# MLA queries in one product of 128 weight columns, and keys and values amid the heads

## The edit

The 128 weight columns of a head now go through one product, whose output has nope on partitions 0 to 63, rope on 64 to 95 and turned rope on 96 to 127 of one bank; the late tokens' product goes to bank 2 or 3. VectorE reads the turned rope from partitions 96 to 127 and writes to 64 to 95. The keys of two heads come from one product of 128 weight columns, and ScalarE copies its upper half down to partitions 0 to 63. After each head's queries TensorE makes one such key product (heads 0 to 3) or one value product (heads 4 to 7), in banks 4 and 5; the absorbed queries move to banks 6 and 7. The wait for all rotated queries moves from ahead of the keys to ahead of the first scores.

```diff
 # TensorE
-            for h in range(MH):
-                b = 3 * (h % 2)
+            def latent_queries(h):
                 if h >= 2:
                     pe.wait_ge(mq_nope, h - 1)
                     pe.wait_ge(mq_rope, h - 1)
                 for k in range(2):
-                    on = dict(start=(k == 0), stop=(k == 1))
-                    mm(ps[0:96, b, :], w_uq[:, k, h, 0:96], zT[:, :, k, :], **on)
-                    mm(ps[64:96, b + 1, :], w_uq[:, k, h, 96:P], zT[:, :, k, :], **on)
+                    mm(ps[:, h % 2, :], w_uq[:, k, h, :], zT[:, :, k, :], start=(k == 0), stop=(k == 1))
                 for k in range(2):
-                    mm(ps[0:96, b + 2, 0:P], w_uq[:, k, h, 0:96], zS[:, k, :], start=(k == 0), stop=(k == 1))
-                for k in range(2):
-                    last = mm(ps[64:96, b + 2, P:2 * P], w_uq[:, k, h, 96:P], zS[:, k, :],
-                              start=(k == 0), stop=(k == 1))
+                    last = mm(late_query_cols(h), w_uq[:, k, h, :], zS[:, k, :], start=(k == 0), stop=(k == 1))
                 last.then_inc(mq_done, 1)
+
+            def latent_keys(u):
+                if u >= 2:
+                    pe.wait_ge(mk_copied, u - 1)
+                if u < 4:
+                    mm(ps[:, 4 + u % 2], w_uk[:, 2 * u:2 * u + 2].rearrange("p h c -> p (h c)"), zT[:, :, 2, :],
+                       start=True, stop=True).then_inc(mk_done, 1)
+                else:
+                    mm(ps[:, 4 + u % 2], zT[:, u - 4, 2, :], w_uv[:], start=True, stop=True).then_inc(mk_done, 1)
+
+            for h in range(MH):
+                latent_queries(h)
+                latent_keys(h)
+            pe.wait_ge(tr_copied, 10)
             pe.wait_ge(mq_nope, MH)
-            pe.wait_ge(mq_rope, MH)
-            for u in range(12):
-                if u >= 4:
-                    pe.wait_ge(mk_copied, u - 3)
-                if u < 8:
-                    mm(ps[0:NOPE, u % 4], w_uk[:, u], zT[:, :, 2, :], start=True, stop=True).then_inc(mk_done, 1)
-                else:
-                    mm(ps[:, u % 4], zT[:, u - 8, 2, :], w_uv[:], start=True, stop=True).then_inc(mk_done, 1)
...
 # ScalarE
-            for u in range(12):
-                act.wait_ge(mk_done, u + 1)
-                bank = ps[:, u % 4]
-                if u < 8:
-                    A(kmT[0:NOPE, u], bank[0:NOPE], ACT.Copy).then_inc(mk_copied, 1)
+                act.wait_ge(mk_done, h + 1)
+                bank = ps[:, 4 + h % 2]
+                if h < 4:
+                    A(kmT[0:NOPE, 2 * h], bank[0:NOPE], ACT.Copy)
+                    A(kmT[0:NOPE, 2 * h + 1], bank[NOPE:P], ACT.Copy).then_inc(mk_copied, 1)
                 else:
-                    A(vm[:, u - 8], bank, ACT.Copy).then_inc(mk_copied, 1)
+                    A(vm[:, h - 4], bank, ACT.Copy).then_inc(mk_copied, 1)
...
 # VectorE
-                V.tensor_tensor(t2, ps[rr, b + 1], c_rope[rr, 1, 0:SEQ], ALU.mult)
+                V.tensor_tensor(t2, ps[turned, h % 2], c_rope[turned, 1, 0:SEQ], ALU.mult)
...
 # TensorE, ahead of the first scores
-                    pe.wait_ge(mk_copied, 12)
+                    pe.wait_ge(mk_copied, MH)
+                    pe.wait_ge(mq_rope, MH)
```

More of the change, by code:

```diff
@@ L348, in probabilities, with late_query_cols @@
             return prob[:, (2 * n + x) % 6] if n < FIRST else probS[:, x]
+        def late_query_cols(h):
+            return ps[:, 2 + h % 2, 0:P]
         def out_banks(t):
@@ L841, in _ @@
             for h in range(MH):
-                b = 3 * (h % 2)
                 act.wait_ge(mq_done, h + 1)
-                A(qm[0:NOPE, :, h, :], ps[0:NOPE, b].rearrange("p (t k) -> p t k", t=TP), ACT.Copy, scale=MLA_SCALE)
-                A(qmS[0:NOPE, h], ps[0:NOPE, b + 2, 0:P], ACT.Copy, scale=MLA_SCALE).then_inc(mq_nope, 1)
-            for u in range(12):
-                act.wait_ge(mk_done, u + 1)
-                bank = ps[:, u % 4]
-                if u < 8:
-                    A(kmT[0:NOPE, u], bank[0:NOPE], ACT.Copy).then_inc(mk_copied, 1)
+                A(qm[0:NOPE, :, h, :], ps[0:NOPE, h % 2].rearrange("p (t k) -> p t k", t=TP), ACT.Copy, scale=MLA_SCALE)
+                A(qmS[0:NOPE, h], late_query_cols(h)[0:NOPE], ACT.Copy, scale=MLA_SCALE).then_inc(mq_nope, 1)
+                act.wait_ge(mk_done, h + 1)
[3 more added lines that the diff above has]
+                    A(kmT[0:NOPE, 2 * h + 1], bank[NOPE:P], ACT.Copy).then_inc(mk_copied, 1)
                 else:
-                    A(vm[:, u - 8], bank, ACT.Copy).then_inc(mk_copied, 1)
+                    A(vm[:, h - 4], bank, ACT.Copy).then_inc(mk_copied, 1)
             for q in range(2):
@@ L857, in _ @@
                 A(qps[:, :, 4 * q:4 * q + 4, :].rearrange("p b h q -> p h b q"),
-                  ps[:, 4 + q].rearrange("p (h b q) -> p h b q", h=4, b=DB), ACT.Copy).then_inc(qs_ready, 1)
+                  ps[:, 6 + q].rearrange("p (h b q) -> p h b q", h=4, b=DB), ACT.Copy).then_inc(qs_ready, 1)
             act.wait_ge(mq_rope, MH)
@@ L1099, in _ @@
                 for k in range(2):
-                    on = dict(start=(k == 0), stop=(k == 1))
-                    mm(ps[0:96, b, :], w_uq[:, k, h, 0:96], zT[:, :, k, :], **on)
-                    mm(ps[64:96, b + 1, :], w_uq[:, k, h, 96:P], zT[:, :, k, :], **on)
+                    mm(ps[:, h % 2, :], w_uq[:, k, h, :], zT[:, :, k, :], start=(k == 0), stop=(k == 1))
                 for k in range(2):
-                    mm(ps[0:96, b + 2, 0:P], w_uq[:, k, h, 0:96], zS[:, k, :], start=(k == 0), stop=(k == 1))
-                for k in range(2):
-                    last = mm(ps[64:96, b + 2, P:2 * P], w_uq[:, k, h, 96:P], zS[:, k, :],
-                              start=(k == 0), stop=(k == 1))
+                    last = mm(late_query_cols(h), w_uq[:, k, h, :], zS[:, k, :], start=(k == 0), stop=(k == 1))
                 last.then_inc(mq_done, 1)
-            pe.wait_ge(mq_nope, MH)
-            pe.wait_ge(mq_rope, MH)
-            for u in range(12):
-                if u >= 4:
-                    pe.wait_ge(mk_copied, u - 3)
-                if u < 8:
-                    mm(ps[0:NOPE, u % 4], w_uk[:, u], zT[:, :, 2, :], start=True, stop=True).then_inc(mk_done, 1)
-                else:
-                    mm(ps[:, u % 4], zT[:, u - 8, 2, :], w_uv[:], start=True, stop=True).then_inc(mk_done, 1)
+            def latent_keys(u):
[10 more added lines that the diff above has]
+            pe.wait_ge(tr_copied, 10)
+            pe.wait_ge(mq_nope, MH)
             for h in range(MH):
-                last = mm(ps[:, 4 + h // 4, (h % 4) * P:(h % 4 + 1) * P], w_ukT[0:NOPE, h], qmS[0:NOPE, h],
+                last = mm(ps[:, 6 + h // 4, (h % 4) * P:(h % 4 + 1) * P], w_ukT[0:NOPE, h], qmS[0:NOPE, h],
                           start=True, stop=True)
@@ L1512, in _ @@
             V.tensor_copy(nc3[64:64 + FH], rest).then_inc(nc_ready, 1)
-            rr = slice(64, 96)
+            rr, turned = slice(64, 96), slice(96, P)
             for h in range(MH):
-                b = 3 * (h % 2)
                 dve.wait_ge(mq_done, h + 1)
                 t1, t2 = prob[rr, 2], prob[rr, 3]
-                V.tensor_tensor(t1, ps[rr, b], c_rope[rr, 0, 0:SEQ], ALU.mult)
-                V.tensor_tensor(t2, ps[rr, b + 1], c_rope[rr, 1, 0:SEQ], ALU.mult)
-                V.tensor_tensor(probT[rr, 0, 0, 0:P], ps[rr, b + 2, 0:P], c_rope[rr, 0, SEQ:NT], ALU.mult)
-                link(V.tensor_tensor(probT[rr, 0, 1, 0:P], ps[rr, b + 2, P:2 * P], c_rope[rr, 1, SEQ:NT], ALU.mult))
+                V.tensor_tensor(t1, ps[rr, h % 2], c_rope[rr, 0, 0:SEQ], ALU.mult)
+                V.tensor_tensor(t2, ps[turned, h % 2], c_rope[turned, 1, 0:SEQ], ALU.mult)
+                V.tensor_tensor(probT[rr, 0, 0, 0:P], late_query_cols(h)[rr], c_rope[rr, 0, SEQ:NT], ALU.mult)
+                link(V.tensor_tensor(probT[rr, 0, 1, 0:P], late_query_cols(h)[turned], c_rope[turned, 1, SEQ:NT], ALU.mult))
                 V.tensor_tensor(qm[rr, :, h, :], t1.rearrange("p (t k) -> p t k", t=TP),
```

## The computation

```python
cq  = _rmsnorm(z[..., OFF_CQ:OFF_CKV], g_q)                     # rank 256
q   = (cq @ w_uq).reshape(B, S, MLA_HEADS, 64 + 32)             # nope 64 | rope 32
q   = concatenate([q[..., :64], _rope(q[..., 64:], pos)], -1)   # x1*cos - x2*sin, x1*sin + x2*cos
ckv = _rmsnorm(z[..., OFF_CKV:OFF_KR], g_kv)                    # rank 128
kv  = (ckv_all @ w_ukv).reshape(B, L, MLA_HEADS, 64 + 64)       # key nope 64 | value 64
mk  = concatenate([kv[..., :64], krope shared by the heads], -1)
mo  = softmax(q @ mk.T * scale, masked) @ kv[..., 64:]
```

## Baseline

| | before |
|---|---|
| time, median of 3 runs | 1869.71 us (1869.4 to 1872.02) |
| span of the profiled execution | 1867.9 us |
| PE busy | 1775.8 us (95%) |
| DVE busy | 1550.2 us (83%) |
| ACT busy | 747.6 us (40%) |
| POOL busy | 1078.3 us (58%) |
| share of the ending chain on PE | 71% |
| line 1402 on that chain (expert loop) | 18% |

### Profiler output for the unedited kernel

How to read it: one execution, slowest core, us unless ns; L and a number is a source line. 1 busy time by engine, 2 the same in 40 slices (tenths; PEclk the granted TensorE clock), 3 DMA queues, 4 the chain that set the end, 5 groups by cost and what they waited for, 6 DMA issues and landing times.

```text
span 1867.9 us, 27782 instructions
## 1 busy us (share of the span) xinstructions
PE 1775.8 (95%) x8965; PEld 1428.1 (76%) x8965; DVE 1550.2 (83%) x3236; ACT 747.6 (40%) x1204; POOL 1078.3 (58%) x773
## 2 busy tenths in 40 slices
PE   6999899999879998988999999999999999999998
PEld 4884455566538787857889888888888888889887
DVE  5215463268898799878999999999999999999999
ACT  4312563133315544433443444344434443443443
POOL 0004000004536477547888788888888888888883
PEclk8999999999999999989999999999999999999999
DMA  7120303234214546559999999999999999999997
GB/s 258 45 66 2 135 1 129 82 107 141 76 61 157 183 156 221 175 212 416 417 417 418 416 408 400 418 413 398 418 417 418 417 417 417 418 416 417 416 417 300
DMA packets 173613, 523.84 MB, mean 280 GB/s; under 512 B 18640, under 2 KB 56592, under 8 KB 169456
## 3 DMA queue, kind: packets, MB, share of 16 engines
q0 software_dynamic: 73728, 268.47, 35.6%
q1 hardware_dynamic: 75056, 229.43, 31.9%
q10 hardware_dynamic: 24768, 25.17, 3.9%
HBM read 489.01 MB, written 33.98 MB: 280 GB/s over the span
## 4 chain that ended last, share of the span: by engine, by line
PE 71%; DVE 15%; ACT 6%; issue 5%; DMA 2%; DVEq 0%; ACTq 0%; SPq 0%
PE ps L1402 18%; PE ps L1422 7%; PE ps L1424 7%; PE ps L1423 7%; PE ps L1271 6%; PE ps L1375 4%; PE ps L1318 4%; DVE ubuf L1809 4%; PE ps L1240 2%; PE ps L1074 2%; PE ps L1075 2%; PE ps L1076 2%; DVE x2Y L1830 1%; DVE x2Y L1834 1%; DVE ul L1446 1%
## 5 line engine op out<-in xcount | busy, mean ns | idle before, releaser
L693 POOL DMA_INDIRECT ubuf<-in_peer_u,ix x256 | 415.9, 1625 | 112.4 <-issue 100.4
L693 POOL DMA_INDIRECT vbuf<-in_peer_v,ix x256 | 406.5, 1588 | 78.0 <-issue 77.7
L1422 PE MATMUL ps<-hh,uh 128*128 128x384 f32 x896 | 305.1, 341 | 9.3 <-DVE ul L1446 9.3
L1424 PE MATMUL ps<-hh,ul 128*128 128x384 f32 x896 | 302.9, 338 | 0.0
L1809 DVE SCALAR_TENSOR_TENSOR ubuf<-ubuf,h2Y 128x1024 f32<-128x1024 f32 x256 | 302.2, 1215 | 0.3 <-DMA ubuf<-in_peer_u,ix 0.3
L1423 PE MATMUL ps<-hl,uh 128*128 128x384 f32 x896 | 301.6, 337 | 0.0
L1402 PE MATMUL ps<-vh,acth 128*128 128x512 f32 x768 | 241.7, 396 | 6.7 <-DVE actl L1446 6.7
L1402 PE MATMUL ps<-vl,acth 128*128 128x512 f32 x768 | 241.9, 396 | 0.0
L1402 PE MATMUL ps<-vh,actl 128*128 128x512 f32 x768 | 240.9, 395 | 0.0
L1422 PEld LDWEIGHTS ps<-hh,uh 128*128 128x128 f32 x896 | 169.6, 189 | 20.6 <-issue 16.4
L1423 PEld LDWEIGHTS ps<-hl,uh 128*128 128x128 f32 x896 | 168.7, 188 | 4.3
(11 more groups left out here) (361 smaller groups left out, 2949.6 us busy)
## 6 DMA issues: line engine op xcount, KB each, us to landing
vb<-in_peer_v SPq DMA_DIRECT2D x129, 512.0 KB, 6.6
ub<-in_peer_uT SPq DMA_DIRECT2D x113, 512.0 KB, 7.0
gbuf<-gate_matrix SPq DMA_DIRECT2D x68, 384.0 KB, 8.3
gate_matrix<-stage ACTq DMA_DIRECT2D x12, 2048.0 KB, 8.2
wpqX<-in_wpq SPq DMA_DIRECT2D x8, 1024.0 KB, 5.0
wpqY<-in_wpq SPq DMA_DIRECT2D x8, 1024.0 KB, 5.9
ua<-in_peer_uT SPq DMA_DIRECT2D x16, 512.0 KB, 4.6
w_oX<-in_w_o SPq DMA_DIRECT2D x4, 1024.0 KB, 7.9
```

Source lines behind the costliest of these rows:

```text
L693: nc.gpsimd.indirect_dma_start(out=dst[slot][:, e, :], out_offset=None, in_=t_in[table], in_offset=bass.IndirectOffsetOnAxis(ix[:, group, ...
L1422: mm(ps[:, 6 + slot, 0:NTD], uh[slot][:, k], hh[:, k], start=(k == 0), stop=False)
L1424: last = mm(ps[:, 6 + slot, 0:NTD], ul[s][:, k], hh[:, k], start=False, stop=(k == KD - 1))
```

## On the chip

Faster: a run takes 1.3% less time than it did.

| | before | after |
|---|---|---|
| time, median | 1869.56 us (1867.32 to 1872.02, 4 runs) | 1845.55 us (1844.08 to 1846.27, 4 runs) |
| span of the profiled execution | 1867.9 us | 1844.1 us |
| PE busy | 1775.8 us | 1750.1 us |
| DVE busy | 1550.2 us | 1554.1 us |
| PE matmul instructions | 8965 | 8893 |

The kernel became 24.0 us faster: a ratio of 0.9872, with an interval of 0.986 to 0.9885. Three of the four times before are those on record ahead of the change (1869.4, 1869.71 and 1872.02 us). "Before" and "after" are the kernel before the change and the changed kernel throughout.

What follows compares the result with a forecast made beforehand. The prediction took TensorE to set the pace around the change. Savings of 20.2 us (queries), 4.7 (keys) and 2.9 (rotation wait), less 0.9 coming back, made 26.9 us: 1842.8 us, range 1838.5 to 1848.

Steps and rivals of the forecast that it cites:

- a product of 128 weight columns costs no more than one of 96: Query products in the head loop: the 128-column product at the 96-column price saves 2.53 us a head, 20.2 us for eight.
- Each product for the keys of two heads: Key products: eight took 8.75 us; four remain at 0.91 to 1.09 us each, 4.7 us less.
- The term for what comes back: Head loop: TensorE's slot becomes 3.6 us, but VectorE's late first rotation and a GpSimd-stretched one give back 0.9 us.
- the late start of VectorE: First rotation: begins only at 156.86, ends near 159.5, while TensorE wants the bank for its third head at 159.0.
- the rotation that GpSimd stretches: VectorE's rotation in the head loop, stretched by GpSimd to 2.84 us, may cost some tenths more.
- the saved time reaches the end: Behind the head loop: all 26.9 us lie on the chain that sets the end; nothing later is tied to absolute time.
- The way to end slower: Rotation from partitions 96-127 to 64-95 takes several times longer, VectorE's slot exceeds 7.4 us, end near 1876 us; slower: chance 0.02.

## Review

### Why the prediction was right, and which of its terms were off

The forecast was 1842.8 us, in a range of 1838.5 to 1848; the kernel took 1845.55 us, 24.0 us less than before, where 26.9 were forecast. The main cause is the one it named: TensorE set the pace where MLA queries, keys and values are made, and the change took products from it. From the first query product to the last value product the stage went from 56.6 to 31.8 us. The pieces, by the two traces: eight heads' query products from 41.4 to 17.3 us (24.1 less); keys and values from 12.4 to 6.9 us (5.5 less); the wait of 2.9 us ahead of the keys gone; against that two new waits of 5.6 us, 1.65 us of half clock behind the second, and 0.4 us of small gaps.

Point by point:

- That a product of 128 weight columns costs no more than one of 96 was right, but the term was mis-sized. The forecast took the price of the narrow products as it stood and left 2.64 us of query products per head; they took 2.16 us. The narrow ones had carried a cost that was not theirs: each change between 96 weight columns from partition 0 and 32 from partition 64. With only the order of the products changed in the kernel before, so that two such changes per head were left of six, a head went from 5.17 to 4.60 us, 0.14 us for each change, and the kernel took 1866.74 us instead of 1869.8. The Trainium skill, TensorEngine Tiling (Array Packing), Key Properties, says that changing the tiling mode drains the engine; the 0.14 us agree with that.
- Each product for the keys of two heads was put at 1.0 us, the middle of 0.91 and 1.09, and the value products at the 0.91 us that they took before; all took 0.86 us. The 1.09 us is the mean of the eight key products before, 8.75 us together, and they held 1.9 us of half clock behind the 2.9 us wait; at full clock they, too, took 0.86 us each. Of the 5.5 us that keys and values lost, 3.4 us are the four products that went, 1.9 us that half clock, and 0.2 us came off the value products, which before followed products of 64 weight columns. Together with the point above that made the change 4.7 us better than forecast.
- The term for what comes back, 0.9 us, was the step that failed. It was 7.25 us: 2.06 us of waiting for the first rotation, 3.54 us for the second, and 1.65 us of half clock. The forecast saw both sources, the late start of VectorE and the rotation that GpSimd stretches, but reckoned with a slot of 3.6 us, so that TensorE arrived later than it did at 3.02, and called the second a matter of tenths. In the trace of before, that stretched step (2.84 us instead of 0.68) cost nothing, because TensorE was busy for 5.17 us a head. With GpSimd's mask multiplication made a 4 by 4 multiplication and a copy the step fell from 3.73 to 0.28 us, the second wait vanished and the kernel took 1840.6 us. With the eight operations for the decay rows, which VectorE does ahead of its first rotation, left out as well, the stage took 25.0 us, against 24.2 us for its products, and the kernel 1839.33 us.
- The granted clock was left out of the sum. Before the change one stretch of it stood at the keys and cost 1.9 us; that one went. Behind the new 3.54 us wait TensorE ran at 1.2 GHz (granted clock 0.50), and the first scores did as well, four passes in 3.48 us; that gave back another 1.3 us.
- That the saved time reaches the end was right: the output projection began 23.4 us earlier, and the whole span was 23.8 us shorter.
- The way to end slower, a rotation several times longer because it reads partitions 96 to 127 and writes 64 to 95, did not come: a rotation took 2.93 us instead of 2.62. Each of its steps now began when the one ahead had ended (0.70 us apart for steps of 0.69 us); before they began 0.61 us apart.

What of the 24.0 us belongs to which half is settled by undoing each. With the one wide query product alone the kernel saved 9.7 us: VectorE's 2.95 us per head then paced the loop, TensorE waited ahead of five of the eight heads, and keys and values still stood behind it. With the keys and values amid the heads alone it saved 7.4 us. The missing 6.9 us (24.0 - 9.7 - 7.4) come from putting them together. By the traces nearly all of it is of two kinds. With the queries alone TensorE waited 10.8 us for rotations in this stage, and the keys' place among the heads alone takes off the 2.9 us that it waited before; both together should leave 7.9 us, and 5.6 us were left: 2.3 us less, since the key and value products run in time that TensorE would otherwise wait. And the half clock among the query products cost about 5.7 us with the queries alone, but 1.65 us in the whole change, 4.1 us less. Queries alone kept the loop busy until 186.3 us; queries, keys and values together were done at 183.4.

The forecast thus landed in its range partly by luck. It missed 4.7 us of gain (3.9 us at the queries, 0.8 us at keys and values) and 8.0 us of cost (6.35 us in what comes back, 0.4 us of gaps, 1.3 us at the scores); 26.9 + 4.7 - 8.0 is 23.6 us, near the 24.0 us measured.

### What to carry to other kernels

When the bounding engine gets faster, look at every long step of its neighbours again: a rotation that GpSimd held for some microseconds cost nothing beside slots of 5.2 us, and 3.5 us of waiting beside slots of 3.0. Fill the slots that the next engine now paces with work that has to be done anyway; here the whole was worth 6.9 us more than its two halves, about 2.3 us of it by the waits and 4.1 us by the half clock behind them. And compare the passes of one product in different surroundings before taking its mean as its price: 0.43 us among its like, 0.49 to 0.52 us between products of another shape.

### What the runs showed of the hardware

- A change between a product of 96 weight columns that lands on partitions 0 to 95 and one of 32 that lands on 64 to 95 costs 0.14 us (5.17 to 4.60 us a head with four changes fewer). The weights of the next product are not loaded ahead there: in the kernel before a load of 32 columns began at 173.29 us and its product at 173.30, while between like products, in the changed kernel, the load began 0.43 us ahead (152.88 and 153.31). From 128 to 96 weight columns there was no such cost: 0.86 us for the two passes behind a value product. Passes of 32, 64, 96 and 128 weight columns took the same 0.43 us among their like.
- VectorE's additions with both inputs in SBUF were held while GpSimd ran an operation that reads SBUF: 3.73 us instead of 0.28 beside the multiplication, 1.06 to 1.68 us instead of 0.68 beside a copy. In the kernel before the products of PSUM with a table ran at their usual 0.68 us beside the same multiplication (started at 162.72 and 162.48 us), and in the changed kernel the addition at 158.82 us kept its 0.68 us beside GpSimd's memset. The Trainium skill, SBUF — State Buffer, Who interferes with whom, says just this: two SBUF inputs contend with a GpSimd instruction that reads SBUF, not with one that only writes it. These rows agree. The hold ended 1.6 us before the recorded end of the multiplication (166.50 and 168.10 us), and in the kernel before an addition took its usual 0.28 us from 166.60, inside the recorded span; recorded spans of GpSimd are rough.
- The half clock moves with the waits ahead of it, and not in step with their length. In the profiled executions it followed waits of 3.54 us (changed kernel), 2.05 us (without GpSimd's multiplication), 3.74 us (without the decay rows), 3.77 us (queries alone) and 2.9 us (ahead of the keys, before), while 2.06 us in the changed kernel and 1.59 us with the products in another order were followed by full clock. The first scores ran at full clock in the kernel before, with the products in another order, with the queries alone, without GpSimd's multiplication and without the decay rows. They ran at half clock in the changed kernel, with the keys and values alone amid the heads, and with both the multiplication and the decay rows left out. The gap just ahead of them was 0.78 us in all eight. What decides between them stays open; it was worth 1.3 us in the changed kernel.
